# RG-LRU stage and last output product without a barrier between them, with the gated weights made by GpSimd

**Trace summary.** One profiled execution on the slowest core, in us unless ns is written; L12 is line 12 of the kernel. 1 busy time (PEld: TensorE's weight loads), 2 busy tenths in 40 slices (PEclk: granted clock), 3 DMA queues, 4 the chain that ended last, 5 costly groups with the idle time before them and its releaser, 6 DMA issues.

```text
span 1374.6 us, 20431 instructions; the slowest of 8 cores (1360.0 to 1374.6 us)
## 1 busy us (share of the span) xinstructions
PE 947.1 (69%) x6514; PEld 448.9 (33%) x6514; DVE 921.0 (67%) x1468; ACT 872.4 (63%) x1301; POOL 122.8 (9%) x123
## 2 busy tenths in 40 slices
PE   0358977587686758878888759976665557741795
PEld 0233433343333324444443324432222222210332
DVE  3364768888788623546463447745899989998675
ACT  4477769698796715565656534436888887794232
POOL 0100010101001050111000100001122220010000
PEclk9968999799897679999999969988878788885798
DMA  9990030303003073757120668731111110002767
GB/s 287 288 215 5 11 33 5 40 1 36 9 5 36 1 121 41 78 89 78 44 32 1 163 148 244 223 120 15 20 20 20 19 14 7 5 0 78 252 210 241
DMA packets 109881, 111.82 MB, mean 81 GB/s; under 512 B 68896, under 2 KB 87504, under 8 KB 108880
## 3 DMA queue, kind: packets, MB, share of 16 engines
q1 hardware_dynamic: 34816, 83.24, 18.8%
q0 software_dynamic: 74960, 27.27, 17.8%
HBM read 108.89 MB, written 25.19 MB: 98 GB/s over the span
## 4 chain that ended last, share of the span: by engine, by line
PE 28%; DVE 25%; issue 17%; ACT 15%; DMA 11%; POOLq 1%; DVEq 1%; SPq 1%; ACTq 1%; POOL 0%
DVE phase L1228 10%; DVE phase L1220 8%; PE psum L759 7%; PE psum L571 6%; PE psum L849 5%; DMA phase<-w_mod 4%; DVE phase L1231 3%; PE psum L629 3%; DMA y_all<-phase 3%; ACT persist L927 1%; ACT phase L1187 1%; ACT phase L1028 1%; DVE persist L1220 1%; DMA o_k<-phase 1%; ACT phase L917 1%
## 5 line engine op out<-in xcount | busy, mean ns | idle before, releaser
L571 PE MATMUL psum<-persist 128*128 128x512 bf16 x1280 | 332.9, 415 | 136.3 <-ACT phase L1172 104.1
L1220 DVE TENSOR_TENSOR phase<-psum,phase 128x512 f32<-128x512 f32 (+3 forms) x224 | 153.7, 704 | 167.9 <-ACT phase L1108 64.1
L571 PEld LDWEIGHTS psum<-persist 128*128 128x128 bf16 x1280 | 130.3, 105 | 318.0 <-issue 203.9
L759 PE MATMUL psum<-persist 128*128 128x512 bf16 x640 | 157.6, 396 | 34.2 <-POOLq L1780 11.1
L849 PE MATMUL psum<-phase,persist 128*128 128x512 bf16 x640 | 154.6, 397 | 26.5 <-DVE phase L1220 26.5
L917 ACT ACTIVATE phase<-phase 128x1024 bf16<-128x1024 f32 x60 | 63.3, 1054 | 134.0 <-DVE phase L1220 127.6
L1220 DVE TENSOR_TENSOR phase<-phase 128x1024 bf16<-128x1024 f32 (+5 forms) x76 | 109.4, 1448 | 31.6 <-ACT phase L1187 25.1
L1228 DVE SCALAR_TENSOR_TENSOR phase<-phase,psum 128x128 f32<-128x128 f32 x304 | 105.2, 346 | 37.5 <-PE psum L665 6.4
L1228 DVE SCALAR_TENSOR_TENSOR phase<-psum,persist,phase 128x256 bf16<-128x256 f32 (+2 forms) x128 | 106.7, 877 | 22.6 <-ACT phase L1145 12.7
L1228 DVE SCALAR_TENSOR_TENSOR phase<-phase 128x512 bf16<-128x512 f32 (+3 forms) x84 | 96.7, 1182 | 18.7 <-ACT phase L1164 14.4
L1093 ACT ACTIVATE phase<-phase 128x768 bf16<-128x768 f32 (+1 forms) x64 | 50.1, 789 | 79.5 <-DVE phase L1220 79.4
(11 more groups left out here) (141 smaller groups left out, 1394.5 us busy)
## 6 DMA issues: line engine op xcount, KB each, us to landing
phase<-xall SPq DMA_DIRECT2D x20, 1024.0 KB, 16.8
phase<-w_mod SPq DMA_DIRECT2D x12, 1024.0 KB, 16.8
xres<-phase SPq DMA_DIRECT2D x10, 1024.0 KB, 7.9
phase<-xres SPq DMA_DIRECT2D x10, 1024.0 KB, 6.8
y_all<-phase SPq DMA_DIRECT2D x10, 1024.0 KB, 8.3
persist<-w_in_e POOLq DMA_DIRECT2D x32, 256.0 KB, 8.9
persist<-w_mod POOLq DMA_DIRECT2D x12, 512.0 KB, 7.4
phase<-pm SPq DMA_DIRECT2D x4, 1280.0 KB, 8.7
```

The lines of the kernel that those rows point to most:

```text
L571: ins = pe.matmul(out, lhsT=w[:, k, c0:c0 + n], rhs=rhs_of(k), start=k == 0, stop=k == 7)
L759: ins = pe.matmul(bk, lhsT=w[:, k, c0:c0 + 128], rhs=hT_all[:, k, t0:t0 + 512], start=k == 0, stop=k == 7)
L1220: return dve.tensor_tensor(out=out, in0=in0, in1=in1, op=op)
```

**Timings so far.**

- time, median of 3 runs: 1375.62 us (1373.6 to 1384.87)
- span of the profiled execution, slowest core: 1374.6 us
- spans of the other cores: 1360.0 to 1372.5 us
- PE busy: 947.1 us, 69%
- DVE (VectorE) busy: 921.0 us, 67%
- ACT (ScalarE) busy: 872.4 us, 63%
- POOL (GpSimd) busy: 122.8 us, 9%

**Computes.**

```python
def odd_mixer(h, w_in, w_out, conv_w, conv_b, gate_w, gate_b, lam, s0):
    xb, g = jnp.split(h @ w_in, 2, axis=-1)
    xc = centred_dwconv(xb, conv_w, conv_b).astype(jnp.float32)
    ...
    for d in range(2):
        gates = ...                      # 128x128 blocks of gate_w on xc
        r, i = sigmoid(gates[0]), sigmoid(gates[1])
        log_a = -RG_C * r * jax.nn.softplus(-lam[d])
        a = jnp.exp(log_a)
        u = jnp.sqrt(-jnp.expm1(2.0 * log_a)) * (i * xc)
        hs, h_fin = linear_recurrence(a, u, s0[:, d])   # d == 1 runs backwards
    y = ((outs[0] + outs[1]) * jax.nn.silu(g)).astype(h.dtype)
    return y @ w_out, jnp.stack(finals, axis=1)
...
xs = xs + gt_s * m_s                     # gate gt: one row of 1024 per condition
y_sample = rmsnorm(xs, final_gain)
```

**Change tried.** The barrier between `rg` and the last `out` goes; semaphores order the two. The arrays of the output stage are laid over others: the eight raw weight tiles and the gate go into the memory of the normalised tokens (`hT_f32`), the gated weights and the residual buffers over arrays of `rg` that fall free one after another. SyncE loads gate and weights once TensorE has done its last projection of `rg`. The sixteen gate multiplications are issued to GpSimd (`woutg1`). In block 7 the projections of the SiLU gate use free PSUM banks for the first two thirds, and the sum and product are made in two parts, columns 0 to 1023 and 1024 to 2559; the first 8 tiles of the output product wait for the first part alone. Two hunks are left out, which do on ScalarE and VectorE what the hunk at line 906 does on TensorE.

```diff
--- before.py
+++ after.py
@@ -121,7 +121,8 @@
 
     PA = Arena(nc, "persist", 25700)
     LA = Arena(nc, "phase", 27400)
-    hT_all = PA.bf16(8 * 2560).rearrange("p (k t) -> p k t", k=8)
+    hT_f32 = PA.f32(8 * 1280)
+    hT_all = hT_f32.bitcast(BF16).rearrange("p (k t) -> p k t", k=8)
     yT_all = PA.bf16(8 * 2560).rearrange("p (k t) -> p k t", k=8)
     hTs = [hT_all[:, :, t0:t0 + T] for t0, T, c_, g_ in SEQS]
     yTs = [yT_all[:, :, t0:t0 + T] for t0, T, c_, g_ in SEQS]
@@ -182,6 +183,9 @@
 
     class NS:
         pass
+
+    RG_AT = {name: 2560 * n for n, name in enumerate(("xc0", "u00", "xc1", "u01", "u10", "u11", "a0", "a1", "a2", "xcb"))}
+    RG_AT.update(gs=24320, gw0=25600, gw1=25856, end=26112)
 
     def lay(ph):
 
@@ -242,25 +246,32 @@
             L.silub = LA.bf16(16).rearrange("p (k c) -> p k c", c=2)
             L.mrow = LA.f32(128)
             L.wm = [yT_all[:, 6 + n, 0:2048].rearrange("p (k n) -> p k n", k=8) for n in range(2)]
-        if kind == "out":
+        if kind == "out" and ph[1] == 0:
             L.gate = LA.f32(2048).rearrange("p (c n) -> p c n", c=2)
             L.raw = [LA.f32(1024) for _ in range(8)]
             L.woutg = [LA.bf16(8 * 1024).rearrange("p (k n) -> p k n", k=8) for _ in range(2)]
             L.xin = [LA.f32(2048).rearrange("p (j n) -> p j n", j=2) for _ in range(3)]
             L.junk = LA.bf16(1024)
             L.stats = LA.f32(40)
-            if ph[1] == 0:
-                L.xn = [LA.bf16(1024) for _ in range(4)]
-            else:
-                L.fg = LA.f32(1024)
-                L.fin = LA.f32(128)
+            L.xn = [LA.bf16(1024) for _ in range(4)]
+        if kind == "out" and ph[1] == 1:
+            L.raw = [hT_f32[:, 1024 * k:1024 * (k + 1)] for k in range(8)]
+            L.gate = hT_f32[:, 8192:10240].rearrange("p (c n) -> p c n", c=2)
+            at = lambda name, n, shift=0: LA.t[:, RG_AT[name] + shift:RG_AT[name] + shift + n]
+            w0 = at("xc0", 4096).bitcast(BF16).rearrange("p (k n) -> p k n", k=8)
+            w1 = at("a1", 4096, 2048).bitcast(BF16).rearrange("p (k n) -> p k n", k=8)
+            L.woutg = [w0, w1]
+            L.fg = at("xc0", 1024, 4096)
+            L.xin = [at(name, 2048).rearrange("p (j n) -> p j n", j=2) for name in ("xc1", "a1", "u01")]
+            L.junk = at("xc1", 512, 2048).bitcast(BF16)
+            L.stats, L.fin = at("end", 40), at("end", 128, 64)
         if kind == "rg":
-            L.xc = [LA.f32(2560) for _ in range(2)]
-            L.u = [[LA.f32(2560) for _ in range(2)] for _ in range(2)]
-            L.a = [LA.f32(2560) for _ in range(3)]
-            L.xc[1], L.u[0][0] = L.u[0][0], L.xc[1]
-            L.xcb, L.gs = LA.bf16(2560), LA.bf16(2560)
-            L.gw = [LA.bf16(512).rearrange("p (n j) -> p n j", j=128) for _ in range(2)]
+            at = lambda name, n: LA.t[:, RG_AT[name]:RG_AT[name] + n]
+            L.xc = [at("xc0", 2560), at("xc1", 2560)]
+            L.u = [[at("u00", 2560), at("u01", 2560)], [at("u10", 2560), at("u11", 2560)]]
+            L.a = [at(f"a{n}", 2560) for n in range(3)]
+            L.xcb, L.gs = at("xcb", 1280).bitcast(BF16), at("gs", 1280).bitcast(BF16)
+            L.gw = [at(f"gw{n}", 256).bitcast(BF16).rearrange("p (n j) -> p n j", j=128) for n in range(2)]
         return L
 
     lays = [lay(ph) for ph in plan]
@@ -505,6 +516,10 @@
 
         return grid(banks[4 + hh])[:, 4 * (a % 2):4 * (a % 2) + 4, 16 * j:16 * j + 16]
 
+    def stage_ends(p):
+
+        return 5 * sum(ph[0] != "rg" for ph in plan[:p + 1])
+
     def rg_pair(n):
 
         return psum[:, 2048 + 1024 * (n % 2):2048 + 1024 * (n % 2 + 1)]
@@ -513,7 +528,11 @@
 
         if kind == "X":
             return 14 * c - 3 if c else 0
-        return 14 * c + i + (1 if kind == "G" else 12 if c < 7 else 11)
+        return 14 * c + i + (1 if kind == "G" else 12 if c < 7 else 9)
+
+    def rg_silu_bank(c, i):
+
+        return psum[:, 1024 * i:1024 * (i + 1)] if c == 7 and i < 2 else rg_pair(rg_turn("S", c, i))
 
     def rg_short(c):
 
@@ -838,14 +857,20 @@
 
         def out(p, l, L):
             if l == 1:
+                q.wait_ge(*sg["rg_fin"].at(7))
+                q.wait_ge(*sg["rg_taken"].at((7, 0, 2, None)))
                 pe.transpose(out=banks[4][0:32, 0:128], in_=rgfin.rearrange("p s d c -> p (s d c)"), identity=ident_f).then_inc(*sg["rg_turned"].up(0))
             for i in range(20):
                 c = out_cond(i)
                 for half in range(2):
                     if i >= 2:
                         q.wait_ge(*sg["out_res"].at((p, i - 2, half)))
+                    elif l == 1:
+                        q.wait_ge(*sg["rg_taken"].at((7, 0, i, None)))
                     for k in range(8):
-                        q.wait_ge(*sg["woutg"].at((p, c, k)))
+                        q.wait_ge(*sg[f"woutg{l}"].at((p, c, k)))
+                        if l == 1 and k == 7:
+                            q.wait_ge(*sg["rg_y"].at((7, 0 if i < 8 else 1)))
                         ins = pe.matmul(banks[2 * (i % 2) + half], lhsT=yT_all[:, k, 128 * i:128 * (i + 1)], rhs=L.woutg[c][:, k, 512 * half:512 * (half + 1)], start=k == 0, stop=k == 7)
                     ins.then_inc(*sg["out_mm"].up((p, i, half)))
                 if l == 0 and i >= 2:
@@ -882,7 +907,12 @@
                     pe.matmul(bk[:, 512 * h:512 * (h + 1)], lhsT=L.gw[c % 2][:, 2 * d + gt, :], rhs=L.xcb[:, RG_BLOCKS[b]], start=True, stop=True).then_inc(*sg["rg_gtmm"].up((c, d, i, h)))
 
             def g(c, i):
-                bk = turn("rg_taken", (c, 0, i, None))
+                if c == 7 and i < 2:
+                    if i == 0:
+                        q.wait_ge(*sg["rg_xc"].at((c, 0)))
+                    bk = psum[:, 1024 * i:1024 * (i + 1)]
+                else:
+                    bk = turn("rg_taken", (c, 0, i, None))
                 for h in range(2 if i < 2 else 1):
                     mm8(bk[:, 512 * h:512 * (h + 1)], wslot["rg", c], 256 * (c // 2 % 2) + 128, 128, lambda k: hT_all[:, k, RG_BLOCKS[2 * i + h]], sg["rg_gmm"].up((c, i, h)))
 
@@ -906,8 +936,9 @@
         q.wait_ge(*sg["cbf"].at(0))
         for p, ph in enumerate(plan):
             stages[ph[0]](p, *ph[1:], lays[p])
-            pe.drain().then_inc(*sg["phase_end"].up(("pe", p)))
-            pe.wait_ge(sg["phase_end"].sem, 5 * (p + 1))
+            if ph[0] != "rg":
+                pe.drain().then_inc(*sg["phase_end"].up(("pe", p)))
+                pe.wait_ge(sg["phase_end"].sem, stage_ends(p))
 
 
     def act_program(act):
@@ -1169,7 +1200,7 @@
                     q.wait_ge(*sg["rg_y"].at(c - 1))
                 n = 1024 if i < 2 else 512
                 q.wait_ge(*sg["rg_gmm"].at((c, i, n // 512 - 1)))
-                act.activation(out=L.gs[:, 1024 * i:1024 * i + n], in_=rg_pair(rg_turn("S", c, i))[:, 0:n], func=AF.Silu).then_inc(*sg["rg_taken"].up((c, 0, i, None)))
+                act.activation(out=L.gs[:, 1024 * i:1024 * i + n], in_=rg_silu_bank(c, i)[:, 0:n], func=AF.Silu).then_inc(*sg["rg_taken"].up((c, 0, i, None)))
 
             def decay(c):
                 for d in range(2):
...
@@ -1554,11 +1586,12 @@
 
             def gated(c, k):
                 q.wait_ge(*out_loaded(l, k).at((l, k)))
-                tt(L.woutg[c][:, k, :], L.raw[k], L.gate[:, c, :], ALU.mult).then_inc(*sg["woutg"].up((p, c, k)))
-
-            q.wait_ge(*sg[f"gate_t{l}"].at(l))
-            for k in range(8):
-                gated(0, k)
+                tt(L.woutg[c][:, k, :], L.raw[k], L.gate[:, c, :], ALU.mult).then_inc(*sg["woutg0"].up((p, c, k)))
+
+            if l == 0:
+                q.wait_ge(*sg[f"gate_t{l}"].at(l))
+                for k in range(8):
+                    gated(0, k)
             if l == 1:
                 q.wait_ge(*sg["fg"].at(p))
             for i in range(20):
@@ -1567,7 +1600,7 @@
                     scale(i - 1)
                 if l == 0 and i >= 5 and i % 4 == 1:
                     turned(p, 1, i // 4 - 1)
-                if i in (2, 3, 4, 6, 7, 8, 10, 11):
+                if l == 0 and i in (2, 3, 4, 6, 7, 8, 10, 11):
                     gated(1, (2, 3, 4, 6, 7, 8, 10, 11).index(i))
             scale(19)
             if l == 0:
@@ -1609,12 +1642,14 @@
                         ins = scan(u[:, sl][:, ::-1], a[:, sl][:, ::-1], u[:, sl][:, ::-1], init)
                 ins.then_inc(*sg["rg_scan"].up((c, d)))
 
-            def total(c):
+            def fin(c):
                 for d in range(2):
                     q.wait_ge(*sg["rg_scan"].at((c, d)))
                     last = L.u[c % 2][d][:, 2048:2560].rearrange("p (s t) -> p s t", s=2)[:, :, 255 if d == 0 else 0]
                     ins = dve.tensor_copy(out=rgfin[:, :, d, c], in_=last)
                 ins.then_inc(*sg["rg_fin"].up(c))
+
+            def total(c):
                 q.wait_ge(*sg["rg_fin"].at(c))
                 tt(L.u[c % 2][0], L.u[c % 2][0], L.u[c % 2][1], ALU.add).then_inc(*sg["rg_sum"].up(c))
 
```

(83 more changed lines are left out.)

**After the run.** The edit cost 0.53% of the run time.

| | before | after |
|---|---|---|
| median of 20 runs, us | 1377.46 | 1385.06 |
| span of the profiled execution, slowest core | 1374.6 | 1386.0 |
| spans of the eight cores in it | 1360.0 to 1374.6 | 1375.8 to 1386.0 |
| DVE busy | 921.0 | 928.4 |
| POOL busy | 122.8 | 179.9 |

The ratio of after to before is 1.0053, with a 95% interval of 1.0039 to 1.0066: a loss of 7 us that is small but clear. The ratios leave out slow executions, in which the cores of a die ran at a lower granted clock: two of the twenty here (1425.69 and 1439.66), two of the kernel before beside the experiments, and one of the two of the last experiment (1438.79).

A forecast was written before the change was run, and what follows sets the result against it. VectorE was taken to bound the output product's start, SyncE's stores the pace from the third on. Start 1265.2 + 17 = 1282, normalisations 1 to 3 us against 2 given back: about -1 us, so 1374 us, range 1359 to 1386.

The forecast's parts named there:

- That the two exclude each other: Last chain: GpSimd's multiplications and VectorE's operations with two inputs in memory add up rather than overlap; cast 1.89 us, beside VectorE 4.35.
- That only the first eight count: Before the output product: eight GpSimd multiplications, 16 to 18 us, add to VectorE's chain: 1265.2 + 17 = 1282.
- The sum: Output product's start: undisturbed chain to 1265.2 plus 17 us of multiplications gives 1282; with later terms, about -1 us overall.
- That the end moves with the start of the output product: Output stage: SyncE's store cadence is untouched, so the kernel's end shifts with the output product's start.
- What the second eight cost behind that: Output stage: second eight multiplications hold VectorE's normalisation 1 to 3 us, against about 2 us given back.
- that cadence itself: Output stores: from the third on, SyncE sets the pace, a store then a waiting load, 9.3 us a pair, untouched.
- The terms as they stand: Start of the output product at 1282, normalisations held 1 to 3 us, about 2 us given back; summed to about -1 us.
- The size of one multiplication: GpSimd gate multiplication of 1024 elements with two inputs: about 2 us, from a 2048-element cast of 1.89 us.
- The base that was compared with: Profile before: last chain begins at 1245.31, last gate multiplication at 1280.61, closing matmul of tile 0 about 1281.8.
- The rival on the faster side: Last chain: VectorE's scans do not exclude GpSimd; start moves 10 to 16 us, about 1362 us; faster by over 1%, 0.15.

The follow-up runs named there:

- the last experiment: Changed kernel with GpSimd's sixteen multiplications all waiting until VectorE has written the first part of block 7's product: 1384.14 us, from a single execution.

**Why the prediction missed the loss.**

The distances below are counted from the start of VectorE's last chain: block 7's multiplication of `u` (at 1245.31 in the profile before), the two directions of scans with a multiplication between them, and then sum and product with the SiLU gate.

**The main cause.** GpSimd's multiplications, which read two inputs from memory, and VectorE's operations with two inputs in memory exclude each other, and VectorE's are the critical chain. With the multiplications on GpSimd the two scans of 2048 elements took 6.37 us instead of 4.48, the short ones 2.7 instead of 0.65, sum and product of 1024 columns 3.11 instead of 1.23. From the first scan to the end of the product's first part nine operations waited, 1.9 to 2.1 us each, 18.0 us together (1.89 + 4.19 + 2.09 + 1.89 + 4.19 + 1.88 + 1.88): 37.8 us for the chain instead of 19.8. With the multiplications put back on VectorE and all else kept as changed, the kernel took 1376.34 us against 1385.06, and the first store came 46.3 us after the start of the chain instead of 57.5 (48.8 before the change). The change thus traded eight multiplications of 1.23 us in one piece for eighteen microseconds of waits and two more for the copies behind them.

**That the two exclude each other: right.** It was read from a cast of 1.89 us alone and 4.35 us beside a VectorE operation. The Trainium skill, "SBUF — State Buffer", section "Who interferes with whom", says that a VectorE instruction with two SBUF inputs contends with a GpSimd instruction that reads SBUF, not with one that only writes. The runs agree on both halves: with a constant written instead (0.95 us a tile) the scans took 4.48 us and the kernel 1363.92. By the same section an instruction with at most one SBUF input, outside the modes that use both ports, is free; that agrees too, as a residual add with one input in PSUM kept its 0.69 us while GpSimd multiplied without a pause.

**That only the first eight count: wrong, and this is the step that failed.** The sum added eight multiplications, 17 us, to a chain of 19.9 us, and so put the start of the output product 36.7 us behind the start of the chain (1282 - 1245.3), the same as before the change. It came after 40.5 us (1252.11 to 1292.64). GpSimd doesn't stop at eight: it goes on with the second set, and every VectorE operation that comes up waits for whichever multiplication is running. Eleven had begun when the first matmul went, as many as the nine operations of the chain and the two copies of the final states behind them. TensorE's first instruction, the transposition of these states, waits for the copies, which took 2.4 us instead of 0.2; the sum had no term for that. With the second eight held back until block 7 was written, the product started after 36.5 us, as the sum had put it, and the first store came at 52.4 us on the mean of the cores instead of 57.5. So this step cost 4.0 us at the start of the product. In time that kernel took 1382.22 us against 1385.06, a difference that isn't clear of the noise.

**That the end moves with the start of the output product: wrong by 2.2 us.** The sum set the first matmul of the new kernel against a matmul of the old one that already closed the first half of tile 0. In the kernel before it was 14.1 us from that closing matmul (1281.98) to the first store (1296.07), with the seven matmuls in front of it done while VectorE still multiplied. In the changed kernel it was 16.3 us from the first matmul, since the transposition stands ahead of all sixteen of tile 0 and they start together, the first at a granted clock of 0.50. Together with the 3.9 us by which the first matmul now came later than that closing one had (40.53 against 36.67 us after the start of the chain) this makes up the 6 us that core 1 lost up to the first store. No run changed this part alone; that seven more matmuls are its price is argued from the order of the queue. The kernel with the second eight held back, whose product started about as early as before the change, was still slower than before (ratio 1.0033, 1.0008 to 1.0059), which fits.

**What the second eight cost behind that.** The prediction charged 1 to 3 us to VectorE's normalisations and gave 2 us back for the multiplications that VectorE no longer makes. Two normalisations took 1.92 us instead of 1.28, and VectorE was busy until 1299.9 with the product's second part, 3.72 us an operation instead of 1.76. That held up the first store; TensorE ran on without a gap from 1292.64 to 1337.7. No gain from the 2 us shows. The likely reason, not tested alone, is that TensorE sets the pace up to the third store (the chain of work that ended last runs on it from 1292.85 to 1320.45) and SyncE's cadence of about 9 us a pair from there on, as the prediction had said of that cadence itself. (Its 9.3 us is the distance from a store to the load behind it; from store to store the kernel before had 9.7.) The terms as they stand (0.2 later, 1 to 3 lost, 2 given back) add up to about 0 and not to -1 us.

**The size of one multiplication: 2 us estimated, 2.34 us measured**, both as the shortest of the sixteen and as the median where all sixteen ran behind the chain. The Trainium skill, "GPSIMD Engine Reference", section "Elementwise — side-by-side cycle accounting", gives 4497 ns for an add of 2048 fp32 elements, from which an estimate for 1024 is 2.25 us; the runs show about that. Eight of them are 18.7 us, 1.7 more than the 17 of the sum.

**The base that was compared with.** The profiled core before the change, the slowest of the eight, had its multiplications on VectorE wait for weights, and its first store came 50.8 us behind the chain's start. Four of the eight cores had less of such waits and needed 46.8 to 47.7. After the change all cores need 56.8 to 58.4, so those four lost 9.5 to 11.2 us where the profiled one lost 6.0. The time follows the slowest core, which may be why it grew by less than the mean distance (8.7 us).

**The forecast as a whole.** 1374 us was forecast; 1385.06 lies inside the range of 1359 to 1386 and within 1%, but the loss of 0.5% wasn't foreseen. The rival on the faster side, that the scans would not exclude GpSimd, falls by the scans' 6.37 us.

**What to carry to other kernels.**

Before work is moved from VectorE to GpSimd, count VectorE's operations with two inputs in memory that run beside it, not the moved work alone: in the chain here each waited about 2 us for a GpSimd operation of 2.34, the short ones most of all in proportion (0.65 us became 2.7). Work of GpSimd that only wrote, and VectorE's adds that took an input from PSUM, did overlap here. VectorE's operations with two inputs in memory didn't overlap with GpSimd's multiplications, and VectorE does the same multiplication in half the time (1.23 against 2.34 us). The first instruction in TensorE's queue matters as well: here a small transposition held back matmuls that were otherwise ready. In the profile such waits are no idle time: they stand as longer durations of the same instruction, so compare the mean of one by shape before and after.

**What the runs showed of the hardware.**

When all sixteen multiplications came behind the chain, GpSimd ran them back to back, and a normalisation of VectorE (1.28 us alone) that the profile starts at 1289.94 took 11.23 us: it ended only after the last multiplication, at about 1300.1, having waited through at least four of them. TensorE stood idle for 6.05 us behind it, and the first store of this core came 63.7 us after the start of the chain against 55.1 to 57.5 on the others. Beside the scans the engines had taken turns, one multiplication for each VectorE operation. What decides between turns and being shut out isn't settled by these runs.

A VectorE copy of two elements per partition waited as well: two took 2.37 us together in the changed kernel and 0.23 with the multiplications back on VectorE. It has one input in memory. A reciprocal of one element per partition kept its 0.15 us beside GpSimd's multiplications.
